# Two groups of a layer's input projection as three fp32r products; half of a 31-tap convolution moved to the key/value stage

**Profile.** The page is one execution under the profiler, slowest core; times in us unless marked ns, Lnnn a source line. Parts: engine busy times, 40 slices in busy tenths (PEclk is TensorE's granted clock), DMA queues, the critical chain, the costliest instruction groups (busy, mean ns, idle before and its releaser), DMA issues.

```text
span 1827.1 us, 32320 instructions
## 1 busy us (share of the span) xinstructions
PE 1805.1 (99%) x12414; PEld 1640.4 (90%) x12414; DVE 1090.6 (60%) x1936; ACT 701.2 (38%) x1051; POOL 245.0 (13%) x267
## 2 busy tenths in 40 slices
PE   9999999999999999999999999999999999999998
PEld 7877777777778999966999999999999999999998
DVE  6898896655557464443446556655555566546554
ACT  3000345344434343242334444444433445444444
POOL 1024200023330230000122000000000000003200
PEclk9999999999999999999999999999999999999999
DMA  8333534466667576487455555555555556555553
GB/s 252 104 115 106 191 107 126 150 194 195 211 195 246 164 261 204 147 323 274 143 167 164 162 163 166 165 161 163 169 161 162 166 150 182 166 161 161 171 162 98
DMA packets 157954, 316.45 MB, mean 173 GB/s; under 512 B 16938, under 2 KB 39482, under 8 KB 152931
## 3 DMA queue, kind: packets, MB, share of 16 engines
q1 hardware_dynamic: 152962, 307.29, 54.2%
q10 hardware_dynamic: 4907, 8.00, 1.4%
HBM read 300.78 MB, written 14.89 MB: 173 GB/s over the span
## 4 chain that ended last, share of the span: by engine, by line
PE 90%; DVE 2%; ACT 1%; DMA 1%; issue 0%; POOL 0%; SPq 0%; DVEq 0%; ACTq 0%; POOLq 0%
PE bank L788 21%; PE bank L1270 21%; PE bank L1272 20%; PE bank L1271 20%; PE bank L1372 2%; PE bank L1384 1%; DMA raw<-in_xa_wo 1%; PE bank L1394 0%; PE bank L1217 0%; PE bank L1183 0%; PE bank L857 0%; PE bank L875 0%; PE bank L1199 0%; PE bank L1210 0%; PE bank L1523 0%
## 5 line engine op out<-in xcount | busy, mean ns | idle before, releaser
L1270 PE MATMUL bank<-hhi,whi 128*128 128x288 f32 x2128 | 631.8, 297 | 2.2 <-DVE hlo L2807 1.5
L1271 PE MATMUL bank<-hlo,whi 128*128 128x288 f32 x2128 | 628.4, 295 | 0.0
L1272 PE MATMUL bank<-hhi,wlo 128*128 128x288 f32 x2128 | 626.2, 294 | 0.0
L2704 DVE TENSOR_TENSOR wlo<-raw,whi 128x1024 fp32r<-128x1024 f32 (+1 forms) x270 | 330.9, 1226 | 377.2 <-ACT whi L1800 376.6
L1800 ACT ACTIVATE whi<-raw 128x1024 fp32r<-128x1024 f32 (+1 forms) x270 | 283.2, 1049 | 510.6 <-PE bank L1272 503.4
L1270 PEld LDWEIGHTS bank<-hhi,whi 128*128 128x128 f32 x2128 | 399.4, 188 | 3.5 <-issue 1.7
L1272 PEld LDWEIGHTS bank<-hhi,wlo 128*128 128x128 f32 x2128 | 401.4, 189 | 0.0
L1271 PEld LDWEIGHTS bank<-hlo,whi 128*128 128x128 f32 x2128 | 400.2, 188 | 0.1
L788 PE MATMUL bank<-hT,raw 128*128 128x288 f32 x1024 | 255.0, 408 | 0.2 <-ACT xbr_a L1636 0.2
L788 PEld LDWEIGHTS bank<-hT,raw 128*128 128x128 f32 x1024 | 192.4, 190 | 54.8 <-issue 3.4
L1770 ACT ACTIVATE khi<-raw 128x1024 fp32r<-128x1024 f32 x66 | 69.9, 1059 | 122.9 <-PE bank L788 122.4
(11 more groups left out here) (518 smaller groups left out, 2335.7 us busy)
## 6 DMA issues: line engine op xcount, KB each, us to landing
raw<-in_ffn_w_down SPq DMA_DIRECT2D x86, 512.0 KB, 3.8
raw<-in_ffn_w_gate SPq DMA_DIRECT2D x80, 512.0 KB, 3.6
raw<-in_ffn_w_up SPq DMA_DIRECT2D x80, 512.0 KB, 3.6
raw<-in_w_in SPq DMA_DIRECT2D x64, 512.0 KB, 3.7
raw<-in_xa_wk SPq DMA_DIRECT2D x32, 512.0 KB, 3.9
raw<-in_xa_wv SPq DMA_DIRECT2D x32, 512.0 KB, 4.1
raw<-in_w_out SPq DMA_DIRECT2D x32, 512.0 KB, 3.9
raw<-in_xa_wq SPq DMA_DIRECT2D x32, 512.0 KB, 4.0
```

The source lines that it names most:

```text
L1270: pe.matmul(out, lhsT=wh[:, wo:wo + P], rhs=xh, start=first, stop=False)
L1271: pe.matmul(out, lhsT=wh[:, wo:wo + P], rhs=xl, start=False, stop=False)
L1272: return pe.matmul(out, lhsT=wl[:, wo:wo + P], rhs=xh, start=False, stop=last)
L2704: tt(wlo[:, s % 2, wsl], raw[:, s % 4, wsl], whi[:, s % 2, wsl].bitcast(F32), ALU.subtract)\
```

**Timings so far.**

- median of 3 runs: 1828.32 us (1827.03 to 1830.0)
- the profiled execution, its own time: 1828.82 us
- its span in the trace: 1827.1 us
- TensorE matmul busy: 1805.1 us (99%)
- VectorE / ScalarE / GpSimd busy: 1090.6 / 701.2 / 245.0 us
- VectorE busy in 230 to 262, 262 to 294, 294 to 326 us: 32.00, 30.46, 13.07 us of 32 each
- TensorE busy in the same three stretches: 32.00, 32.00, 32.00 us
- TensorE busy in 326 to 358 us; granted clock in 358 to 400 us: 29.80 us of 32; 0.96
- VectorE busy in 400 to 450 and 500 to 550 us (key/value stage): 25.96 and 26.86 us of 50
- last evacuation of group 5, 6 and 7 of the projection starts: 240.66, 281.39, 319.20 us

**Task.**

```python
h = _rmsnorm(x, norm_mix_w)                                  # 288 x 2048
a_v, a_g, b_u, c_z, c_xbc, c_dt = split(h @ w_in)            # w_in: 2048 x 4112
ya = _conformer_conv(a_v, a_g, ...)   # gate, 31-tap depthwise convolution, layer norm, silu: 512 channels
yb = _s5(b_u, ...)                    # scan, gelu, 512 x 512 gated product
yc = _mamba2(c_z, c_xbc, c_dt, ...)   # 4-tap convolution of 1536 channels, SSD
x = x + concat([ya, yb, yc]) @ w_out
x = x + _cross_attention(_rmsnorm(x), mem_k, mem_v, ...)     # mem_k, mem_v = _rmsnorm(mem) @ xa_wk, @ xa_wv
x = x + _conv_ffn(_rmsnorm(x), ...)
```

**Change tried.** The last two groups (slabs 48 to 63) are multiplied as three fp32r products of split weights and split input. ScalarE and VectorE write `xlo` (8 tiles during the setup, 8 at the end of the S5 scans) and ScalarE writes `xhi` over `hT` behind group 5. The splits of the slabs use `ihi` and `raw_lo`. VectorE interleaves the splits with the convolution's taps: 24 of the 30 taps of tiles 0 and 1, and all sample parts, stand ahead of the first split; tiles 2 and 3 get their prompt taps in the key/value stage (`LATE_TAPS`), where the layer norm of this branch and its sums now are as well (`CONF_AT`). The stores of the exported states are issued by SyncE and no longer by ScalarE. Some buffers change places for this.

```diff
...
+        SPLIT_AT = 48
+        N_SPLIT = NA - SPLIT_AT
+        LATE_TAPS = {11: 2, 13: 2, 14: 2, 15: 1, 16: 1, 19: 2, 20: 2, 21: 1, 22: 1, 25: 2, 26: 2, 27: 1, 28: 1,
+                     31: 1, 32: 2, 33: 1, 34: 1, 37: 2, 38: 2, 39: 1}
+        CONF_AT = 44
...
+                    split = sl >= SPLIT_AT
+                    if split:
+                        pe.wait_ge(*at("kw_lo", sl - SPLIT_AT + 1))
                     for m in range(GM):
                         if s == 0 and g > 0:
                             pe.wait_ge(*at("in_read", 4 * (g - 1) + m + 1))
                         for kk in range(2):
+                            if split:
+                                k = 2 * s + kk
+                                if sl == SPLIT_AT and m == 0 and kk == 0:
+                                    pe.wait_ge(*at("x_lo", KT))
+                                if sl < SPLIT_AT + 8 and m == 0:
+                                    pe.wait_ge(*at("x_hi", k + 1))
+                                q = split_mm(B[m][:, 0:T], ihi[:, sl % 2, :], raw_lo[:, sl % 4, :], kk * GW + m * P,
+                                             xhi[:, k, :], xlo[:, k, :], k == 0, k == KT - 1)
+                                continue
                             if g == 0 and m == 0:
                                 pe.wait_ge(*at("hmix", 2 * s + kk + 1))
                             q = mm(B[m][:, 0:T], w[:, kk, m * P:(m + 1) * P], hT[:, 2 * s + kk, :],
@@ -886,7 +950,10 @@
...
+            def x_round(tiles):
+                for k in tiles:
+                    a(xlo[:, k, :], hT[:, k, :], ACT.Copy).then_inc(S("x_round"), 1)
+
+            sc_.wait_ge(*at("x_out_there", 16))
+            sc_.wait_ge(*at("hmix", KT))
+            x_round(range(8))
...
+            x_round(range(8, KT))
...
+            def x_high(tiles):
+
+                for k in tiles:
+                    wait_used_A(sc_, SPLIT_AT - 8 + k // 2)
+                    sc_.wait_ge(*at("x_lo", k + 1))
+                    a(xhi[:, k, :], hT[:, k, :], ACT.Copy).then_inc(S("x_hi"), 1)
+
+            def in_split(x):
+
+                wait_raw(sc_, x // 4, x % 4)
+                if x >= SPLIT_AT + 2:
+                    wait_used_A(sc_, x - 2)
+                if x == SPLIT_AT:
+                    sc_.wait_ge(*at("s5_prod", 2 * SJ))
+                    sc_.wait_ge(*at("s5_turned", 2 * SJ))
+                a(ihi[:, x % 2, :], raw[:, x % 4, :], ACT.Copy).then_inc(S("kw_hi"), 1)
+
+            x_high(range(8))
             sc_.wait_ge(*at("late_loaded", 48))
             for t in range(MT):

                 a(zs[:, :, :].rearrange("p a b -> p (a b)")[:, 0:D], mtok[:, t, :], ACT.Square,
                   accum_out=msum[:, t:t + 1]).then_inc(S("mem_sq"), 1)
                 sc_.wait_ge(*at("mem_sq", t + 1))
+            in_split(SPLIT_AT)
+            x_high(range(8, 14))
             in_evac(5)
-            taps_c(range(8, 12), "tap_c_late")
-            sc_.wait_ge(*at("mem_v", 1))
-            a(msum[:, 2:4], msum[:, 2:4], ACT.Sqrt).then_inc(S("mem_s"), 1)
-            sc_.wait_ge(*at("mem_v", 2))
-            for t in range(MT):
-                a(mtok[:, t, :], mtok[:, t, :], ACT.Copy, scale=msum[:, 4 + t:5 + t]).then_inc(S("memn"), 1)
-
-            for m in range(4):
+            in_split(SPLIT_AT + 1)
+            x_high(range(14, KT))
...
+            for x in range(SPLIT_AT, NA):
+                if x == NA - 1:
+                    wait_used_A(sc_, x - 1)
+                    k_split(0)
+                elif x > SPLIT_AT:
+                    in_split(x + 1)
+                if x == 48:
+                    taps_c((8, 9), "tap_c_late")
+                if x == 49:
+                    taps_c((10, 11), "tap_c_late")
+                if x == 50:
+                    sc_.wait_ge(*at("mem_v", 1))
+                    a(msum[:, 2:4], msum[:, 2:4], ACT.Sqrt).then_inc(S("mem_s"), 1)
+                if x == 51:
+                    sc_.wait_ge(*at("mem_v", 2))
+                    mem_rows(0, 0, D)
+                if x == 52:
+                    s5_tanh(0)
+                    s5_tanh(1)
+                if x == 53:
+                    mem_rows(1, 0, D // 2)
+                if x == 54:
+                    mem_rows(1, D // 2, D)
+                    cat_b_high(0)
+                    cat_b_high(1)
+                    s5_tanh(2)
+                    s5_tanh(3)
+                if x == 55:
+                    in_evac(6)
+                    cat_b_high(2)
+                    cat_b_high(3)
+                if x == 56:
+                    compact()
+                if EXPORT_AT + 1 <= x < EXPORT_AT + 6:
+                    export_read(x - EXPORT_AT - 1)
+                if 58 <= x < 62:
+                    silu_c((2 * x - 116, 2 * x - 115))
+                if x == 62:
+                    mem_hi(0)
+                    mem_hi(1)
+                    silu_c((8,))
+                if x == 63:
+                    mem_hi(2)
+                    mem_hi(3)
+                    in_evac(7)
...
+            def x_low(tiles):
+
+                for k in tiles:
+                    v.wait_ge(*at("x_round", k + 1))
+                    tt(xlo[:, k, :], hT[:, k, :], xlo[:, k, :].bitcast(F32), ALU.subtract).then_inc(S("x_lo"), 1)
+
+            x_low(range(8))
...
+                if j == SJ - 1:
+                    x_low(range(8, 12))
...
+            x_low(range(12, KT))
...
+            for w in range(1, 25):
+                conv_a(0, w)
+                if w % 2 == 0:
+                    conv_a_sample((w // 2 - 1) // 3, (w // 2 - 1) % 3)
+                if w == 11:
+                    s5_y(2)
+                if w == 13:
+                    s5_y(3)
+            in_split(SPLIT_AT)
+            for w in range(25, 28):
+                conv_a(0, w)
+            in_split(SPLIT_AT + 1)
+            me.reach(tap["sample"])
+            for w in range(28, WA):
+                conv_a(0, w)
             v.wait_ge(*at("mem_sq", 2))
...
+            conv_steps = {49: (0, 1), 50: (2, 3), 51: (4, 5), 52: (6, 7), 54: (8, 9), 56: (10, 11), 57: (12, 13),
+                          58: (14, 15), 59: (16, 17)}
+            for x in range(SPLIT_AT + 1, NA):
+                if x == NA - 1:
+                    k_split(0)
+                else:
+                    in_split(x + 1)
+                for n in conv_steps.get(x, ()):
+                    conv_c(n)
+                if x == 50:
+                    v.wait_ge(*at("mem_s", 1))
+                    v.reciprocal(msum[:, 4:6], msum[:, 2:4]).then_inc(S("mem_v"), 1)
+                if x in (53, 55):
+                    gated(x - 53)
+                    gated(x - 52)
+                    gate_lo(x - 53)
+                    gate_lo(x - 52)
+                if x >= 62:
+                    mem_lo(2 * x - 124)
+                    mem_lo(2 * x - 123)

...
+                for _ in range(LATE_TAPS.get(y, 0)):
+                    conv_a(1, late)
+                    late = late + 1
+                if y == CONF_AT + 1:
+                    v.wait_ge(*at("conf_mm", 1))
+                    for t in range(4):
+                        stt(va[:, t, :], B[2][:, 0:T], -1.0 / 512, va[:, t, :], ALU.mult, ALU.add)\
+                            .then_inc(S("centred"), 1)
+                if y == CONF_AT + 5:
+                    v.wait_ge(*at("conf_s", 1))
+                    me.link(v.reciprocal(conf_root[:, :], conf_root[:, :]))
+                if y == CONF_AT + 6:
+                    for t in range(4):
+                        stt(va[:, t, :], va[:, t, :], col(C_LNW + t), conf_root[:, :], ALU.mult, ALU.mult)\
+                            .then_inc(S("conf_scaled"), 1)
+                if y in (CONF_AT + 11, CONF_AT + 12):
+                    for t in (0, 1) if y == CONF_AT + 11 else (2, 3):
+                        v.wait_ge(*at("cat_a_hi", t + 1))
+                        tt(hlo[:, t, :], va[:, t, :], hhi[:, t, :].bitcast(F32), ALU.subtract)\
+                            .then_inc(S("cat_a"), 1)
                 if y % 8 == 7:
                     kv_out(y // 8)
                 if y == GATE_AT:
...
```

More of the change, by code:

```diff
@@ L133, in hymba_step @@
         lev.close()
+        lev = ExitStack()
+        xlo = alloc(lev, "xlo", [P, KT, T], F32R)
+        lev.close()
         xT = sb("xT", [P, KT, T])
@@ L167, in hymba_step @@
         xbr_a = alloc(lev, "xbr_a", [P, 7, XP + NB * XS])
-        alloc(lev, "cat_lo_room", [P, 24 * T - 8 * T - 7 * (XP + NB * XS)])
-        xbr_b = alloc(lev, "xbr_b", [P, 5, XP + NB * XS])
+        lev.close()
+        lev = ExitStack()
+        alloc(lev, "hhi_room", [P, KT, T])
+        va = alloc(lev, "va", [P, 4, T])
+        alloc(lev, "cat_b_lo_room", [P, 4, T])
+        over = ExitStack()
+        conf_root = alloc(over, "conf_root", [P, T])
+        over.close()
+        up = alloc(lev, "up", [P, 4, UP + NB * US])
         lev.close()
@@ L199, in hymba_step @@
         kT = sb("kT", [P, KT, NM])
+        lev = ExitStack()
```

(203 more changed lines are left out.)

111 lines of the change are left out of this document (26 added, 85 removed).

**After the run.** Change in run time: -0.43%.

The kernel after takes 1820.17 us (median of 5 runs, 1818.47 to 1822.6) against 1828.65 us before (1827.03 to 1830.46). The ratio is 0.9957, with a 95% interval of 0.9946 to 0.9968, so the change gains 8.5 us by the medians. In the profiled executions the spans are 1820.4 and 1827.1 us, 6.7 us apart; the profiled execution after is one of the slower ones of its kernel (1822.08 us).

A forecast was written before the change was run, and what follows sets the result against it. TensorE, busy 99% of the span, was taken to bound the kernel. From 1828.3 us, 11.1 us of faster matmuls came off and 5 + 0.5 us of waits and late taps were added: about 1822.7, predicted 1822.5 us (1816 to 1831).

The forecast's parts named there:

- The gain: Last two projection groups: 128 tiles, each 0.398 us as three fp32r products instead of 0.485 us plain f32, saving 11.1 us.
- The waits: New TensorE waits for slab preparation by ScalarE and VectorE: about 5 us in the projection, 0.5 us for late taps.
- where I had counted 0.5: Key/value stage: late taps, 24 us of VectorE work where it is near half busy, add 0.5 us.
- 1 us for the first split: Start of the split groups: VectorE's first low part comes at about 242, TensorE wants it at 241; 1 us waiting.
- the next three slabs: After the first split: taps between splits make about 3.5 us a slab against 3.18, costing 1 to 2 us.
- two places where VectorE waits inside a slab for the gate's high parts: VectorE waits for ScalarE's gated-branch high part, the second time behind group 6's evacuation; 1 to 2 us each.
- A cost that I put among the risks only: Eight early low parts delay S5 scans, first split 5 us later, engines wait mutually; about 1834 us; slower had chance 0.15.
- The sum: Whole kernel: 1828.3 - 11.1 + 5 + 0.5, about 1822.7 us.

**Why the prediction was right, and which of its sizes were off.**

The forecast was 1822.5 us (1816 to 1831) and faster; 1820.17 us was measured, against 1828.65 us before.

- **The gain: right, and the main cause.** I said that TensorE bounds the kernel and that each of 128 tiles of the last two groups falls from 0.485 to 0.398 us, 11.1 us in all. The main cause of the measured gain is this rate: with only the three fp32r products turned back into one plain f32 matmul, and every split, wait and moved tap kept, the kernel took 1830.44 us against 1820.17 us, and two tiles again took 0.97 us in place of 0.81. The Trainium skill, "FP8 and Floating Point Precision", section "TensorE Precision Notes", counts four passes through the array for true FP32. The trace agrees: 0.485 us over four is 0.121 us, and 288 columns, one a cycle at the granted 2.4 GHz, are 0.120 us. The three products take 0.133 us each, so 3/4 of the time isn't quite reached: 0.398/0.485 is 0.82.
- **The move of half the convolution and its norm: rightly counted as no gain of its own.** With the move alone, and no split, the kernel took 1827.61 us against 1828.69 us before (25 runs), no difference by the interval of the ratio (0.9983 to 1.0003). The 3.9 us of norm sums that left the projection (two rows of 2.1 us busy) came back in the key/value stage. My sum never named them; leaving them out was harmless only because both ends cancel. But the move is what leaves room for the gain: with all taps back in the projection beside the splits, in the one placement that was tried, the kernel took 1826.12 us. VectorE came late to splits, TensorE waited 4.2 us in the two groups in place of 1.6, and behind the longest wait, of 2.5 us, the granted clock fell (0.79 over 8 us).
- **The waits: right in kind, too large.** I added 5.5 us for new waits and 3.4 us were found up to the end of the key/value stage: 2.6 in groups 6 and 7, 0.5 ahead of them, 0.3 in the key/value stage, where I had counted 0.5. Term by term: I counted 1 us for the first split, because I let VectorE reach it at 240.5; it reached it at 239.28 and TensorE began the split groups at 240.77 with no wait. I counted 1 to 2 us over the next three slabs: the trace shows 0.16 us of idle time at slab 50, and gaps of a tenth at others. I counted 1 to 2 us at each of two places where VectorE waits inside a slab for the gate's high parts. The first was there with 1.43 us at slab 55, and with the low parts put behind the split it shrank to a wait of 0.46 us at slab 56; the two groups then took 64.95 us in place of 66.09. The second, behind the evacuation of group 6, cost no visible idle time: there ScalarE's table load and most of its evacuations ran inside the last slab, its high parts were ready at 277.8, and the next split was done at 280.0, while TensorE, with the transposes of an export ahead of the slab, began it at 280.71. I had counted ScalarE's work from the end of the slab.
- **A cost that I put among the risks only.** The early parts of the input's split were to delay the S5 scans by up to 5 us. They moved the start of the gated input on VectorE from 204.98 to 205.52 and the end of group 5 from 240.66 to 241.19 us. The low parts ran where VectorE had idled for GpSimd, at the end of the scans.
- **The sum.** 11.1 - 3.4 = 7.7 us is the lead that the traces show at the end of the key/value stage (7.77). At the end of the span 6.7 us are left: the trace of the kernel after has a wait of 1.37 us for `xT`, where the one before has 0.28 us. I had no term for it; it lay between none and 1.37 us in six traces, so single traces don't show whether the change causes it. The medians are 8.5 us apart, because the profiled execution of the kernel after was 1.9 us above the median of its kernel, and that of the kernel before 0.2 us. Of the 2.3 us between forecast and median, 2.1 us is the size of the waits (5.5 - 3.4).

**What to carry to other kernels.**

A kernel bound by TensorE in plain f32 keeps the gain of three fp32r products only where VectorE and ScalarE prepare a slab faster than TensorE finishes it; add up, for each slab, all that stands in the list of the slower of the two, not its average busy share. Make room first by moving work to a stage where that engine idles; such a move was worth nothing by itself here (1827.61 against 1828.69 us), and with the taps put back 6.0 of the 8.5 us were gone. In lists that run in order, put the piece that the bounding engine waits for ahead of pieces that wait for a third engine, and count preparation from the time at which its input is ready, not from the end of the slab.

**What the runs showed of the hardware that I had not expected.**

**The clock behind a wait of 2.2 us falls in some executions and not in others.** In the key/value stage TensorE waits 2.2 us for `vtok` in every kernel here. The windows of the kernel after, and of the kernel with the gate's low parts behind the split, over the same stretch:

```profile
347.00:355.00 8.00, 8.00 (x40) 6.72 (x40) 3.74 (x6) 2.11 (x2) 0.00 (x0) 0.82 0.56 157
```

```profile
347.00:355.00 8.00, 8.00 (x47) 6.72 (x46) 6.22 (x10) 2.33 (x3) 0.00 (x0) 1.00 0.84 257
```

The mean granted clock is 0.82 in the one, so that a part of the window ran at 1.2 GHz, and 1.00 in the other, which stayed at 2.4 GHz; from the first to the second key/value evacuation it took 371.97 - 338.92 = 33.05 us against 369.46 - 338.00 = 31.46 us. Four of the six profiled executions show the dip and take 33.02 to 33.05 us there, and two don't and take 31.44 and 31.46 us, with the same wait. So 1.6 us of difference between two single executions can be nothing but this. It is no part of the 6.7 us between the traces of the kernels before and after, which both have the dip. A second place behaves alike: from 880 to 890 us the mean granted clock is 0.83 in the first of the two kernels and 1.00 in the second.

The Trainium skill, "TensorE: Matmul & The Clock Gate", section "What's actually happening", has the clock default to the lower level and activity release it, and calls the number of slow matmuls at a kernel's start variable from run to run. The rows agree that the outcome varies: behind the same wait of 2.2 us the mean was 0.82 in one execution and 1.00 in another.

**VectorE is held up beside GpSimd.** Eight equal low parts of the input stand in VectorE's timeline at the end of the S5 scans of the kernel after (the duration is that of four):

```profile
196.58 1.54 DVE L2385 TENSOR_TENSOR xlo<-hT,xlo 128x288 fp32r<-128x288 f32 x4
...
200.44 3.91 DVE L2385 TENSOR_TENSOR xlo<-hT,xlo 128x288 fp32r<-128x288 f32 x4
```

GpSimd was idle during the first four and multiplied without a gap from 200.67 to 203.4 us during the others:

```profile
200.67 1.35 POOL L759 TENSOR_TENSOR hAB<-gri,tabC 128x512 f32<-128x512 f32 x1 [5.59 <-DVE hri L2470]
201.98 1.49 POOL L761 TENSOR_TENSOR hAB<-gri,tabS 128x512 f32<-128x512 f32 x1
```

Equal work of VectorE took 2.5 times as long there. Taken one by one, the last four low parts took 0.45, 1.52, 1.52 and 0.66 us, so the two in the middle lasted about as long as the multiplications of GpSimd. The trace of the kernel before shows the same with another instruction, 0.41 us while GpSimd was idle and 1.49 us beside a multiplication of GpSimd from 188.79 to 190.24 us:

```profile
184.93 0.41 DVE L2367 TENSOR_TENSOR gri<-tAB 128x256 f32<-128x256 f32 x1
...
189.04 1.49 DVE L2367 TENSOR_TENSOR gri<-tAB 128x256 f32<-128x256 f32 x1
```

That the two contend is read from these places; no run tested it by itself.
